# Three compressed tiles alone in the key stage; values, keys and query tiles placed elsewhere in a two-block transformer

**Profiler page.** How to read it: one execution, slowest core, us unless ns; L and a number is a source line. 1 busy time by engine, 2 the same in 40 slices (tenths; PEclk the granted TensorE clock), 3 DMA queues, 4 the chain that set the end, 5 groups by cost and what they waited for, 6 DMA issues and landing times.

```text
span 1711.7 us, 32526 instructions
## 1 busy us (share of the span) xinstructions
PE 1654.7 (97%) x12061; PEld 1522.1 (89%) x12061; DVE 1139.6 (67%) x1899; ACT 890.7 (52%) x1420; POOL 28.6 (2%) x74
## 2 busy tenths in 40 slices
PE   8999999998999998999999999999899998999998
PEld 7898999897899997999889889998899998689997
DVE  5868777776687777555647775556755567565555
ACT  7366555654565556444556464445544455464443
POOL 4000000000000000000000000000000000000000
PEclk9999999998999999999999999999999999799999
DMA  9446666573366666666475546666466665146662
GB/s 269 136 135 201 194 184 184 168 156 95 98 197 187 185 187 223 185 185 186 156 222 169 188 158 189 186 188 168 143 194 185 183 176 158 50 132 189 184 185 83
DMA packets 393611, 292.73 MB, mean 171 GB/s; under 512 B 33419, under 2 KB 365476, under 8 KB 393152
## 3 DMA queue, kind: packets, MB, share of 16 engines
q1 hardware_dynamic: 390448, 280.83, 56.4%
q0 software_dynamic: 2944, 10.80, 1.9%
q10 hardware_dynamic: 144, 0.07, 0.0%
HBM read 290.59 MB, written 1.07 MB: 170 GB/s over the span
## 4 chain that ended last, share of the span: by engine, by line
PE 89%; DVE 7%; ACT 2%; issue 1%; DMA 0%; DVEq 0%; SPq 0%; ACTq 0%
PE ps L391 28%; PE ps L392 27%; PE ps L393 27%; DVE w_lo L382 2%; DVE SQ L572 1%; DVE H L579 1%; PE ps L2014 1%; PE ps L2013 1%; PE ps L900 0%; ACT x_hi L469 0%; DVE x_lo L502 0%; PE ps L1736 0%; PE ps L456 0%; DMA H<-in_x 0%; DVE A L1602 0%
## 5 line engine op out<-in xcount | busy, mean ns | idle before, releaser
L391 PE MATMUL ps<-x_hi,w_hi 128*128 128x256 f32 x2672 | 761.0, 285 | 8.9 <-DVE x_lo L502 4.3
L392 PE MATMUL ps<-x_hi,w_lo 128*128 128x256 f32 x2672 | 756.7, 283 | 0.0
L393 PE MATMUL ps<-x_lo,w_hi 128*128 128x256 f32 x2672 | 756.6, 283 | 0.0
L382 DVE TENSOR_TENSOR w_lo<-raw,w_hi 128x1024 fp32r<-128x1024 f32 x532 | 646.3, 1218 | 29.8 <-ACT w_hi L375 29.0
L375 ACT ACTIVATE w_hi<-raw 128x1024 fp32r<-128x1024 f32 x532 | 542.7, 1046 | 79.8 <-PE ps L393 72.7
L391 PEld LDWEIGHTS ps<-x_hi,w_hi 128*128 128x128 f32 x2672 | 512.9, 192 | 17.6 <-issue 11.7
L392 PEld LDWEIGHTS ps<-x_hi,w_lo 128*128 128x128 f32 x2672 | 513.1, 192 | 4.4
L393 PEld LDWEIGHTS ps<-x_lo,w_hi 128*128 128x128 f32 x2672 | 512.9, 192 | 0.0
L696 ACT ACTIVATE sl<-gs 128x256 f32<-128x256 f32 x88 | 37.0, 420 | 397.8 <-DVE gs L801 397.7
L801 DVE TENSOR_TENSOR gs<-ps,R 128x256 f32<-128x256 f32 x88 | 37.3, 424 | 276.0 <-PE ps L393 276.0
L391 PE MATMUL ps<-w_hi,h_hi 128*128 128x512 f32 x528 | 207.2, 392 | 2.1 <-DVE h_lo L725 2.1
(11 more groups left out here) (286 smaller groups left out, 1274.2 us busy)
## 6 DMA issues: line engine op xcount, KB each, us to landing
raw<-in_ffn_w_up SPq DMA_DIRECT2D x176, 512.0 KB, 3.9
raw<-in_ffn_w_down SPq DMA_DIRECT2D x132, 512.0 KB, 4.5
raw<-in_ffn_w_gate SPq DMA_DIRECT2D x88, 512.0 KB, 4.7
raw<-in_hgrn_w_in SPq DMA_DIRECT2D x32, 512.0 KB, 5.3
raw<-in_gmlp_w_in SPq DMA_DIRECT2D x32, 512.0 KB, 4.3
raw<-in_gmlp_w_out SPq DMA_DIRECT2D x16, 512.0 KB, 3.8
raw<-in_hgrn_w_out SPq DMA_DIRECT2D x8, 512.0 KB, 3.5
raw<-in_dsa_w_in SPq DMA_DIRECT2D x16, 256.0 KB, 4.7
```

What stands on the lines that cost most here:

```text
L382: nc.vector.tensor_tensor(w_lo[:, s, :], raw[:, s, :], w_hi[:, s, :].bitcast(F32), ALU.subtract)\
L391: pe.matmul(o, whi, xhi, start=first, stop=False, skip_group_check=not group)
L392: pe.matmul(o, wlo, xhi, start=False, stop=False, skip_group_check=not group)
L393: return pe.matmul(o, whi, xlo, start=False, stop=last, skip_group_check=not group)
```

**Old kernel.**

- median of the runs: 1716.9 us
- the profiled execution's own time: 1713.5 us
- its span: 1711.7 us
- mean granted TensorE clock: 0.986
- TensorE busy: 1654.7 us (97%)
- VectorE busy: 1139.6 us (67%)
- ScalarE busy: 890.7 us (52%)
- chain that ended last: TensorE 89%, VectorE 7%, ScalarE 2%, issue 1%

**Reference program.**

```python
def shared_kv(h, ...):                         # after layer 0
    n = rms_norm_2(h, kv_norm_g)
    ckv = n @ w_dkv                            # 1024 -> 256 + 64
    c, k_rope = ckv[..., :256], ckv[..., 256:]
    c = rms_norm_2(c, kv_a_norm_g)
    k_rope = apply_rope(k_rope, cos, sin)
    kv = (c @ w_ukv).reshape(b, s, 8, 128 + 128)
    return kv[..., :128], k_rope, kv[..., 128:]    # keys, rotated part, values
...
h = h + 0.5 * rms_norm_2(swiglu(rms_norm_2(h, ffn_pre_g[1, 0]), ...), ...)    # f4, needs no keys
n = rms_norm_2(h, mix_pre_g[1])
q = (rms_norm_2(n @ w_dq, q_norm_g) @ w_uq).reshape(b, s, 8, 128 + 64)
q_rope = apply_rope(q[..., 128:], ...)
sc = q_nope @ k_nope.T + q_rope @ k_rope.T     # by heads, causal
o = softmax(sc * 192 ** -0.5) @ v
m = o.reshape(b, s, 1024) @ w_o
```

**Patch.** The kv stage computes the three compressed tiles only, k by k for all three; the input of ffn4 is split straight from the PSUM banks of the turn as each k is done. The sum of squares for the compressed norm is taken after ffn4's third tile pair, its root by a power on GpSimd, and the normed compressed rows are split into `kc_hi` and `kc_lo` near the end of ffn4. The values are computed around the turn of the mla stage, the keys between the compressed query tiles and the others, beside the query norm. The compressed queries are multiplied by their norm ahead of their split, so that tiles behind it are only copied out of PSUM, by ScalarE. The four tiles that are rotated come first, then two query tiles; the other six are computed within the first steps of the attention.

```diff
-    phase("kv", [feat(dkv, 0), feat(dkv, P), twice(dkv, 256)]
-          + [[(lambda s: ..., None, hh)] for hh in range(4)])
+    phase("kv", [feat(dkv, 0), feat(dkv, P), twice(dkv, 256)])
...
 # ffn_pe, f == 4
             up_part(2, 0, 2)
             if f != 4:
                 pe.wait_ge(*once("r_done", n_))
+            else:
+                pe_sum(pe, "kc", ps[:, 7, 0:L], 2, rtmp)
+                pe.wait_ge(S("kc_v"), 1)
             down_part(0, 0, 0, c0 + 6)
...
 # plain_dve, f == 4
             for i in range(3):
                 it(i, 0, i)
+            if f == 4:
+                dve.wait_ge(S("sum_done"), 1)
+                nc.vector.tensor_scalar(RT[:, :], ps[:, 7, 0:L], 1.0 / 256, 1e-6, ALU.mult, ALU.add).then_inc(S("kc_v"), 1)
...
 # GpSimd
+            pool.wait_ge(S("kc_v"), 1)
+            nc.gpsimd.tensor_tensor(R2[:, :], RT[:, :], mhalf[:, 0:1].broadcast_to([P, L]), ALU.pow).then_inc(S("kc_r"), 1)
...
 # kv_pe
             pe_turn(pe, "kv")
-            for t in range(3):
-                pe.wait_ge(lo_done, c0 + t + 1)
-                feat_tile(pe, ps[:, KV_BANK[t], 0:L], c0 + t, x_wait="kv" if t == 0 else None).then_inc(used, 1)
-                if t == 1:
+            pe.wait_ge(lo_done, c0 + 3)
+            for k in range(KT):
+                pe.wait_ge(*x_tiles("x_lo_done", "kv", k + 1))
+                for t in range(3):
+                    whi, wlo = wv((c0 + t) % RING, KT)
+                    mm = mm3(pe, ps[:, KV_BANK[t], 0:L], whi[:, k, :], wlo[:, k, :], x_hi[:, k, :], x_lo[:, k, :], k == 0, k == KT - 1)
...
+                if k == 5:
                     pe_spread(pe, "kv")
-            pe.wait_ge(S("kept"), 4)
-            pe_sum(pe, "kc", ps[:, 7, 0:L], 2, gs)
-            pe_rope(pe, "kv", 0, kr, 3)
-            for h in range(NH_M):
...
 # kv_act: the input of ffn4, k by k
-            for q in range(4):
-                act.wait_ge(*x_tiles("x_lo_done", "kv", 2 * q + 2))
-                nc.scalar.activation(SQ[:, 2 * q:2 * q + 2, :]..., turn_bank("kv", q), ACT.Copy).then_inc(S("kept"), 1)
+            for q in range(4):
+                if q < 3:
+                    act.wait_ge(S("kv_k"), 2 * q + 2)
+                else:
+                    act.wait_ge(used, c0 + 3)
+                for k in (2 * q, 2 * q + 1):
+                    nc.scalar.activation(x_hi[:, k, :], turn_bank("kv", q)[:, (k % 2) * L:(k % 2) * L + L], ACT.Copy,
+                                         scale=vcol("ffn_pre_g_2", 16 + k)).then_inc(S("x_hi_done"), 1)
...
 # mla_pe
+            value_chunk(0)
+            pe_turn(pe, "ml")
+            value_chunk(1)
+            for t in range(4):
+                pe.wait_ge(lo_done, c0 + 2 + t + 1)
+                if t < 2:
+                    pe.wait_ge(S("kv_v"), 2)
+                feat_tile(pe, ps[:, t, 0:L], c0 + 2 + t, x_wait="ml" if t == 0 else None).then_inc(used, 1)
+                if t == 1:
+                    pe.wait_ge(S("kv_v"), 4)
+                    pe_spread(pe, "ml")
+                    pe_rope(pe, "kv", 0, kr, 6)
...
+            for h in range(3):
+                key_tile(h)
+            pe_sum(pe, "mq", ps[:, 0, 0:L], 4, SQ)
+            for h in range(3, NH_M):
+                key_tile(h)
...
+            rope_tile(0)
+            rope_tile(1)
+            pe_rope(pe, "ml", 0, qr[:, 0, :], 4)
+            rope_tile(2)
+            pe_rope(pe, "ml", 1, qr[:, 1, :], 5)
+            rope_tile(3)
+            pe_rope(pe, "ml", 2, qr[:, 2, :], 6)
+            query_tile(0)
+            pe_rope(pe, "ml", 3, qr[:, 3, :], 7)
+            query_tile(1)
...
+            def between(h):
+                if h < 5:
+                    query_tile(h + 3)
+                elif h == 5:
+                    pe.wait_ge(S("ml_q"), 8)
...
 # mla_dve: the query norm ahead of the split
+            dve.wait_ge(S("root_done"), 1)
+            linked(dve, nc.vector.reciprocal(R2[:, :], RT[:, :]))
+            for j in range(4):
+                nc.vector.tensor_tensor(cA[:, j, :], cA[:, j, :], R2[:, :], ALU.mult).then_inc(S("mq_n"), 1)
```

More of the change, by code:

```diff
@@ L148, in two_blocks_kernel @@
     ffn("ffn3")
-    phase("kv", [feat(dkv, 0), feat(dkv, P), twice(dkv, 256)]
-          + [[(lambda s: s.rearrange("p (k h m) -> p k h m", k=2, h=4), None, hh)] for hh in range(4)])
+    phase("kv", [feat(dkv, 0), feat(dkv, P), twice(dkv, 256)])
     ffn("ffn4")
-    phase("mla", [feat(dq, j * P) for j in range(4)] + [None] * 6 + [rows(T["mla_w_o_2"][0], k) for k in range(8)])
+    phase("mla", [None] * 2 + [feat(dq, j * P) for j in range(4)] + [None] * 8
+          + [rows(T["mla_w_o_2"][0], k) for k in range(8)])
     ffn("ffn5")
@@ L155, in two_blocks_kernel, with by_heads @@
     size = {n: e - start[n] for n, e in zip(start, list(start.values())[1:] + [TOTAL])}
-    kv0 = start["kv"] + 3
-    for n in range(4):
[L158 to L168, removed]
+    m0 = start["mla"]
+    def by_heads(c, K, H, src):
+        chunks[c] = [((lambda s, k=k: s.rearrange("p (k h m) -> p k h m", k=K, h=H)[:, k]), src(k)) for k in range(K)]
+    for n in range(2):
+        by_heads(m0 + n, 2, 4, lambda k: ukv[:, k, 4 * n:4 * n + 4, P:2 * P])
+        by_heads(m0 + 6 + n, 2, 4, lambda k: ukv[:, k, 4 * n:4 * n + 4, 0:P])
+        by_heads(m0 + 8 + n, 4, 4, lambda k: uq[:, k, 4 * n:4 * n + 4, P:192])
+    for n in range(4):
+        by_heads(m0 + 10 + n, 4, 2, lambda k: uq[:, k, 2 * n:2 * n + 2, 0:P])
     up_w = {0: kpn(T["ffn_w_up"][0]), 1: kpn(T["ffn_w_up"][1])}
@@ L188, in two_blocks_kernel @@
         h_lo = sb("h_lo", [P, 2, L], F32R)
+        kc_hi = sb("kc_hi", [P, 2, L], F32R)
+        kc_lo = sb("kc_lo", [P, 2, L], F32R)
+        mhalf = sb("mhalf", [P, 1])
         H = sb("H", [P, TB, D])
@@ L512, in dve_roots @@
             d.then_inc(S("diag_done"), 1)
-        R_BANK = {n: {"gm": 0}.get(n, 7) for n in TURNS}
-        KV_BANK = (0, 1, 6)
+        R_BANK = {n: {"gm": 0, "kv": 0}.get(n, 7) for n in TURNS}
+        KV_BANK = (6, 7, 1)
         def pe_spread(pe, n):
@@ L628, in up_part @@
                     pe.wait_ge(lo_done, c + what + 1 + RING * n)
+                    if f == 4 and i0 == 0:
+                        if what == 0:
+                            pe.wait_ge(*once("r_done", "kv"))
+                        else:
+                            pe.wait_ge(S("kv_rin"), 1)
                     if i0 >= 2:
@@ L711, in ffn_act @@
                 it(i, 0, i)
+                if f == 4 and i == 1:
+                    for j in range(2):
+                        act.wait_ge(S("kc_c"), j + 1)
+                        nc.scalar.activation(rtmp[:, j, :], cA[:, j, :], ACT.Square).then_inc(S("sq_act"), 1)
             with act.Fori(1, 10) as n:
@@ L715, in ffn_act @@
             it(21, 0, 21)
+            if f == 4:
+                for j in range(2):
+                    act.wait_ge(S("kc_n"), j + 1)
+                    nc.scalar.activation(kc_hi[:, j, :], cA[:, j, :], ACT.Copy, scale=vcol("kv_a_norm_g_2", j)).then_inc(S("kc_hi"), 1)
             root_table(act)
@@ L817, in plain_dve @@
                 it(2 * n + 2, n - 1, 4)
+            if f == 4:
+                dve.wait_ge(S("kc_r"), 1)
+                for j in range(2):
+                    nc.vector.tensor_tensor(cA[:, j, :], cA[:, j, :], R2[:, :], ALU.mult).then_inc(S("kc_n"), 1)
             it(21, 0, 21)
+            if f == 4:
+                for j in range(2):
+                    dve.wait_ge(S("kc_hi"), j + 1)
+                    nc.vector.scalar_tensor_tensor(kc_lo[:, j, :], cA[:, j, :], vcol("kv_a_norm_g_2", j),
+                                                   kc_hi[:, j, :].bitcast(F32), ALU.mult, ALU.subtract).then_inc(S("kc_lo"), 1)
         def ffn_dve(dve, f):
@@ L1256, in two_blocks_kernel, with att_pe @@
         DSA_COUNT = {"lps": 8, "lsb": 16, "mn": 16, "exp": 32, "tps": 16, "pt": 16, "ops": 8, "xhi": 8, "xlo": 8}
-        def att_pe(pe, n, NH, per, c_out, logits, value):
+        def att_pe(pe, n, NH, per, c_out, logits, value, between):
             def out_part(t, part=(0, 1, 2, 3)):
@@ L1267, in att_pe @@
                     logits(g, ps[:, g % 2, 0:ATT_W]).then_inc(S("at_lps"), 1)
+                between(h)
                 g = h - 2
@@ L1301, in att_pe, with att_act @@
             out_part(KT - 1, (2, 3)).then_inc(used, 1)
-        def att_act(act, n, NH, per, c_out):
+        def att_act(act, n, NH, per, c_out, between):
             for h in range(NH + 5):
@@ L1330, in att_act, with att_dve @@
                     split_hi(act, c_out + t + HI_AHEAD)
-        def att_dve(dve, n, NH, per, c_out, scale, bias):
+        def att_dve(dve, n, NH, per, c_out, scale, bias, between):
             for h in range(NH + 5):
@@ L1873, in dve_rope @@
             nc.vector.tensor_tensor(x, rtmp[:, 0, :], rtmp[:, 1, :], ALU.add).then_inc(S(f"{n}_rope"), 1)
[L1875 to L1902, removed]
         def kv_pe(pe):
@@ L1932, in kv_pe @@
-            pe.wait_ge(S("tok_done"), 1)
-            for n in range(2):
```

(192 more changed lines are left out.)

51 lines of the change are left out of this document (6 added, 45 removed).

**Forecast.** TensorE was taken to set the time. Key stage -19.8, work coming back +12.4, rotation -4.1 and attention -6 gave -17.5 us, from 1716.9 to 1699 us, range 1690 to 1708.

**Effect.** New time over old: 0.9874, so faster.

| | before | after |
|---|---|---|
| median of the runs | 1718.9 us (4 runs, 1715.81 to 1725.29) | 1696.8 us (4 runs, 1695.09 to 1701.25) |
| ratio, 95% interval | | 0.9874 (0.9852 to 0.9896) |
| the profiled execution's own time, its span | 1713.5 us, 1711.7 us | 1695.5 us, 1693.3 us |
| mean granted TensorE clock | 0.986 | 0.993 |
| TensorE busy | 1654.7 us | 1641.9 us |

The change is 1.3% faster. The code ahead of the key stage is the same in both kernels, but that stretch ended 2.5 us later in the profiled execution of after, so the stages are compared from marks of their own.

What follows compares the result with a forecast made beforehand.

Steps and rivals of the forecast that it cites:

- The key stage loses 19.8 us: Key stage of 29.3 us: only 72 matmuls (8.6 us) stay, 9.5 us with broadcast and small waits, so 19.8 us leave.
- The values cost 3.5 us: Boundary that takes the values: 24 matmuls of 512, 5.8 us, less 2.3 us of TensorE idle time, about 3.5 us remain.
- Keys, key rotation and a wait of 1 us in the norm: Beside the query norm: 48 key matmuls 5.8 us, key rotation 0.4 us, 1 us wait as keys hide the norm in part.
- Sum of squares and a wait in ffn4: Moved into the next layer: 0.7 us of matmuls and about 1 us in which TensorE waits for VectorE.
- 4.1 us of idle time in the rotation go: Query rotation: TensorE works 1.65 of 5.8 us; query tiles cover the idle time, so 4.1 us go.
- The clock gives 7 us back: First attention heads, at clock 0.53, lose about 10 us; query tiles between heads regain 7 us, less 1 us new waits.
- The strongest way to the other side: Clock stays low in attention with six query tiles; VectorE delays the next layer's start by 8 us: about 1720 us.

**Why the prediction was right, and where its reason was not.**

The prediction was 1699 us, with 1690 to 1708 as its range; the kernel took 1696.8 us, 0.9874 of before (0.9852 to 0.9896). The forecast gain was 17.5 us, or 1.0%; the measured one is 1.3%, and the traces show 20.8 us of it from the start of the key stage to the next layer behind the attention. So the gain was undersized by 3.3 us: 1.6 in the rotation and the clock, 1.2 in the values, 0.4 each in the key stage and in ffn4, less 0.2 in keys and norm. The time came nearer than that, as the kernel before itself took 1718.9 us in four runs and not the 1716.9 of three from which the forecast was worked out. The gain has two halves of similar size, and both come mostly from time in which TensorE was idle or slow, since almost all the matmuls were only moved.

**The main cause, first half: the query rotation and the clock, 11.7 us.** Before, TensorE worked 1.65 of the 5.8 us in which VectorE rotated the queries, and then ran the first heads at a granted clock of 0.53. With 30 matmuls that nobody reads put into that gap, and nothing else changed, the old kernel took 0.9953 of its time, its first heads had a clock of 1.00, and the stretch from the first tile behind the query norm to the next layer's first matmul fell from 84.99 to 75.81 us: 9.2 us were the clock. Hiding the rotation behind query tiles then takes 4.1 us more: with the old order of the queries and a filled gap the changed kernel takes 75.61 us there, with all query tiles ahead of the attention and the rotation hidden 71.55 us, both at full clock. With the old order put back in the changed kernel and the gap left empty, 27.8 us ran at 0.51 and the kernel took 0.9992 of before.

**Second half: the key and value stage, 9.1 us.** The stage fell from 29.37 to 9.15 us, and 11.1 us came back elsewhere: 1.3 in ffn4, 2.3 for the values, 7.4 for keys and norm. Between two kernels that differ in this half alone, both with the rotation's gap filled and the heads at full clock, the ratios were 0.9953 and 0.9898, which is 9.4 us. TensorE's idle time from the key stage's turn to the end of the norm fell from 7.8 to 3.3 us. The clock has a part here too, which the prediction did not name: behind the wait for the compressed norm the old key stage ran 4.0 us at 0.57, with key matmuls of 0.21 us instead of 0.12. That is worth some 1.5 us by the 16 matmuls in it, an estimate. How the rest divides was not tried by runs.

Point by point:

- *The key stage loses 19.8 us, since 72 matmuls at 0.12 us stay.* Measured 20.2 us.
- *The values cost 3.5 us, since the boundary has 2.3 us of idle time.* Measured 2.3 us. The value matmuls took 5.5 us and filled the 2.3 us of idle time, about as forecast. Most of the rest came from the transposes between them, which ran in one piece and no longer in two with a wait between. Of before, then of after:

```profile
1414.59 1.09 PE L456 MATMUL ps<-cst,H 128*128 128x128 f32 x8 [0.57 <-DVE H L579]
1416.70 1.32 PE L456 MATMUL ps<-cst,H 128*128 128x128 f32 x8 [1.02 <-DVE H L579]
```

```profile
1400.17 1.91 PE L458 MATMUL ps<-cst,H 128*128 128x128 f32 x16
```

- *Keys, key rotation and a wait of 1 us in the norm, 7.2 us together.* Measured 7.4 us. The keys do hide the norm: with the sum of squares behind all eight keys, the wait behind the norm was 4.3 us instead of 2.0, and the kernel took 0.9913 of before where the change took 0.9874. But their copies on ScalarE, in one list with the norm's splits, were also what the first rotated tile waited for in the end.
- *Sum of squares and a wait in ffn4, 1.7 us.* Measured 1.3 us; the wait was 0.5 us.
- *4.1 us of idle time in the rotation go.* Measured 4.1 us, between the two kernels at full clock above.
- *The clock gives 7 us back, less 1 us for new waits.* Here lies the step that missed. The clock gave 9.2 us, and the query tiles between the heads cost 1.75 with their waits, so the two errors partly cancel. The reason was also wrong in a part: the prediction expected "most of the full clock" from query tiles "between the heads". With all query tiles computed ahead and the heads bare, the clock was 1.00 as well, and the stretch was 1.75 us shorter than in the change (0.9862 of before). What kept the clock was that no long gap stood before the heads. The tiles between the heads put query copies into ScalarE's list, for one of which TensorE waited 1.6 us.
- *The strongest way to the other side, about 1720 us: a low clock in the attention and a late start of ffn4.* Neither came: the heads had a clock of 1.00, and ffn4 lost 1.3 us. A low clock in the attention was a real danger, though: with the rotation last the changed kernel had it, in bare heads, and took 1714.4 us.

The Trainium skill (TensorE: Matmul & The Clock Gate, HAM oscillation) says that idle gaps of TensorE let the hardware throttle it to half its clock. The traces agree: 0.53 behind the gap, and 1.00 with the gap filled. The same page (Part 1) says that activity releases the throttle. Here the clock stayed at about 0.5 for more than 20 us, though the profile shows TensorE as busy in all of them (21.70 of 21.70 us). What brought it back is open: in the kernel before it rose some 2 us after the first value matmuls had joined the logits, with the rotation last some 7 us after.

What stays open: the kernel with the rotation last was expected some 8 us below before and was only about 1 us below (-1.2 to 3.9). Its trace still has the 9.1 us. It loses 2.8 us to a longer low clock in the heads and 1.3 us behind them, where the clock was low again (0.58 over 4.0 us). The remaining 5.0 us lie in unchanged code ahead of the key stage, 3.0 of them in the first stage, where the clock was 0.93 from 75 to 100 us and 1.00 in before. This does not come from its edit as such: the kernel before with the filled gap, whose code is that of before up to there, reached the key stage 4.2 us late with the same 0.93. Why the ten runs of the kernel with the rotation last all lie so high was not tried.

**What to carry to other kernels.**

Price an idle gap of the matmul engine by its length and by the clock of what follows: here a gap of 4 us cost 4 us plus 9 us. A filler of a few throwaway matmuls in the gap separates the two prices, and tells whether a reordering works by hiding a wait or by keeping the clock. Before spreading work over a pipelined stage, try it in one piece ahead of that stage: here the spreading bought nothing and cost 1.75 us between marks, as it put entries into the in-order list of another engine.

**What the runs showed of the hardware that was not expected.**

- The low clock can last far longer than the gap that set it off, and for how long differed with what followed: 21.7 us at 0.53 (kernel before) and 27.8 us at 0.51 (rotation last) in heads that begin with float32 logit matmuls. Behind a gap of the same length (6.0 us, 1.72 busy), followed by dense rotated tiles, it was only 5.9 us at a mean of 0.71, with the sum of squares put behind all keys. In the old key stage it was 4.0 us at 0.57, with dense key tiles behind 2.0 us of idle time in 7.6; and behind the query norm of the changed kernel, 2.0 us idle in 7.7, the clock was 1.00. The first of these, in the kernel before:

```profile
1456.80:1478.50 21.70, 21.70 (x57) 12.81 (x57) 8.30 (x25) 5.76 (x22) 0.00 (x0) 0.53 0.01 1
```

- The same bare heads hold the full clock once they have it: 1.00 over 16.8 us with all query tiles ahead, and over 20.0 us with the gap filled.

- The clock also differs between executions in code that is the same. In the first stage, from 75 to 100 us, it was 1.00 in the trace of before and 0.93 in that of after. The key stage's turn, ahead of which TensorE's work is the same in all kernels, came between 1194.5 and 1195.7 us in the three traces with 1.00 in that stretch, and at 1197.6, 1199.3, 1200.1 and 1200.7 us in the four with 0.93. Meanwhile the stretch from there to the end of the norm repeated within 0.1 us between kernels with the same code in it (238.24 and 238.25; 229.10, 229.11, 229.11 and 229.16). The same stretch of before, then of after:

```profile
75.00:100.00 25.00, 22.96 (x558) 19.01 (x557) 22.53 (x32) 10.80 (x16) 0.00 (x0) 1.00 0.42 113
```

```profile
75.00:100.00 25.00, 21.98 (x535) 17.51 (x534) 19.89 (x29) 7.88 (x12) 0.00 (x0) 0.93 0.38 106
```

So changes of a few us are better read between marks in the traces than from two spans.
